# Five row buffers, a product of its own for the expert counts, and an earlier slot-table copy in the router of a hybrid diffusion step

## The chip, the cores and the metric

The kernel runs on one core of one Trainium2 chip. The metric is the device time of one execution in microseconds (us). All data are float32.

## The reference

The reference is one inference step of a two-layer backbone (DEPTH = 2) over 640 tokens of width 1024: 128 prompt tokens and 512 latent tokens, in five tiles of 128. A layer has modulated norms, an input projection into attention, a gated recurrence and a Fourier mix, an output projection, and then the part that matters here: a router that picks one group of four and two experts of its four for every token, and a mixture of 16 gated MLPs.

```python
def _hier_moe(h, w_gr, b_gr, w_er, b_er, w_gate, w_up, w_down):
    t = h.reshape(B * L, D)
    lg = (jnp.einsum('td,dg->tg', t, w_gr) + b_gr)
    pg = softmax(lg)
    g_idx = jnp.argmax(lg, axis=-1)
    g_w = take_along_axis(pg, g_idx)
    le = (jnp.einsum('td,de->te', t, w_er) + b_er).reshape(-1, N_GROUPS, EXPERTS_PER_GROUP)
    top_v, top_i = lax.top_k(le[chosen group], MOE_TOP_K)
    w2 = softmax(top_v) * g_w
    ...                                    # gate: w2 at the two chosen experts, 0 elsewhere
    for each expert e:
        hid = silu(t @ w_gate[e]) * (t @ w_up[e]) * gate[:, e]
        out = out + hid @ w_down[e]
```

## The kernel before

Each engine has its own program, written out in order; semaphores tie them together. TensorE (PE) multiplies, VectorE (DVE) and ScalarE (ACT) evacuate and plan, GpSimd (POOL) issues the gathers, SyncE (SP) issues the weight loads.

The mixture is computed on gathered rows. A token has two choices, so there are 1280 assignments; each expert's assignments are padded to blocks of 64 slots, and 18 tiles (MT) of 128 slots are worked off in a loop. To do so the router makes a plan on the chip, once per layer:

- TensorE forms the logits (L1863, L1867). DVE (L1316 to L1359) picks group and experts and leaves one-hot rows `both` (signal `rt_m`, first of three), their sum over the five token tiles in `rt[:, 380:396]` (second), and the arguments of the softmaxes (third).
- TensorE transposes the normed activations `hT` into token rows, one tile t at a time (L1875); ACT copies each into `hrow` (L908) and sends it to `h_rows` in HBM (L911). `hrow` has two buffers, so tile t waits until the store of tile t - 2 has landed (L907). SP issues the load of expert 0's down weights, and behind it in its queue (in layer 0 also behind the sixth modulation product) those of experts 2 and 3, once all five copies are made (`hr_sb`, L458).
- TensorE counts: a triangular product gives each assignment its rank (L1885, L1887), a product with ones the total of each expert (L1889). One signal `rk_ps` stands behind both. DVE then works out tiles and slots (L1363 to L1391), which TensorE turns into the slot table `slot_tok`, the token of every slot, with ten products (L1896, signal `tb_ps`).
- Meanwhile DVE works out where each tile's experts lie (L1396 to L1408, signal `rt_ok`), then copies the slot table out of PSUM (L1415, signal `tb_ok`). POOL waits for `tb_ok` and for all stores of `hrow`, and gathers the rows of tile 0 (L620). TensorE transposes them (L1916); ACT and DVE copy them (`half_x`) and copy the second expert's weights (`copy_gate_up`); then `gate_up` starts (L1931, L1933).

In layer 0 alone TensorE also computes the next layer's modulation in this stretch: six products of `cond` with streamed weights (`ada_product`, L1554, 8 matmuls shown as 16 records each), each evacuated by ACT into `mrow` and turned into columns (`ada_columns`, L1561, 4 records). Products 0 and 1 run ahead; the columns of 0 and 1 stand ahead of the ranks, products 2 and 3 with their columns between the ranks and the table, products 4 and 5 with theirs behind it. ACT loads its Silu table (L920) only behind the sixth evacuation. TensorE then waits for `mods_half`, which DVE signals after L1426 (`modulation_rows`), before it goes on to `slots_in(0)`; this wait guards the PSUM banks that the products and columns used, until `down(0)` writes them.

Of the kernel before, what the change touches and what calls it, by code (L numbers as in the profile page):

```python
# [180 lines left out]
def nth(l, n, i, ways=2):  # L181

    return l * ((n + ways - 1 - i % ways) // ways) + i // ways + 1
# [35 lines left out]
def build_program(nc, A, C, outs):  # L219
    y_prompt, y_sample, o_ck, o_cv, o_sf, o_sb = outs  # L220
    ctx = ExitStack()
    with ctx:
# [75 lines left out]
        yb = scr_flat[:, 0:2048].rearrange("p (b d) -> p b d", b=2)  # L298
        hrow = scr_flat[:, 0:2048].rearrange("p (b d) -> p b d", b=2)
        y1 = pT_flat[:, 0:TT * D].rearrange("p (t d) -> p t d", t=TT)  # L300
# [6 lines left out]
        def bank(b, n=512, off=0):  # L307
            return ps[:, b * 512 + off:b * 512 + off + n]
# [328 lines left out]
        def _(act):  # L637
# [136 lines left out]
            for l in range(DEPTH):  # L774
# [128 lines left out]
                for t in range(TT):  # L903
                    n = l * TT + t
                    act.wait_ge(hr_ps, n + 1)
                    if nth(l, TT, t) > 1:
                        act.wait_ge(hr_out[t % 2], 16 * (nth(l, TT, t) - 1))  # L907
                    A_(hrow[:, t % 2, :].rearrange("t (k p) -> t k p", k=KC),  # L908
                       ps[:, 1024 * (t % 2):1024 * (t % 2) + D].rearrange("t (p k) -> t k p", k=KC), ACT.Copy).then_inc(hr_sb, 1)
                    act.wait_ge(hr_sb, n + 1)  # L910
                    act.dma_start(h_dram[t * P:(t + 1) * P, :], hrow[:, t % 2, :]).then_inc(hr_out[t % 2], 16)  # L911

# [86 lines left out]
        def _(dve):  # L999
# [127 lines left out]
            for l in range(DEPTH):  # L1127
# [232 lines left out]

                dve.wait_ge(rk_ps, l + 1)
                cnt, ntl, inc, exc = R(640, 16), R(656, 16), R(672, 16), R(100, 16)
                seq(V.tensor_scalar(cnt, bank(6, 16, 80), 1.0 / TS, None, ALU.mult))  # L1363
                begun = scr_flat[:, 5120:5120 + 16 * MAX_NT].rearrange("p (e j) -> p e j", j=MAX_NT)
# [4 lines left out]
                seq(V.tensor_tensor(exc, inc, ntl, ALU.subtract))  # L1369

                pos = R(210, 80)
                seq(V.scalar_tensor_tensor(pos.rearrange("p (t e) -> p t e", t=TT),
# [17 lines left out]
                for c in range(2):  # L1390
# [9 lines left out]
                                    K["tileno"][:, TN_STEP:TN_STEP + NE - 1].unsqueeze(1).to_broadcast([P, 2 * MT, NE - 1]), ALU.mult))  # L1400
                seq(V.tensor_reduce(where, cmp[:, :, 0:NE - 1], AX_X, ALU.add))
                V.tensor_scalar(tile_at, where, float(EXPERT_AT[0]), None, ALU.add)
                V.tensor_scalar(second_no, holder[:, 1::2], float(NE * l + 1), None, ALU.add)
# [9 lines left out]

                dve.wait_ge(tb_ps, l + 1)
                V.tensor_copy(slot_tok[:], bank(6, MT, P)).then_inc(tb_ok, 1)  # L1415

                dve.wait_ge(rt_e, 2 * (l + 1))
# [6 lines left out]
                seq(V.tensor_tensor(wgt[:, :, 1], R(375, 5), R(360, 5), ALU.mult))  # L1424
                if l + 1 < DEPTH:
                    modulation_rows(l + 1, 0, 0, ADA_EARLY).then_inc(mods_half, 1)  # L1426

# [25 lines left out]

                dve.wait_ge(rt_ok, l + 1)
                copy_gate_up(0)
                half_x(0)
                for i in range(MT + 1):
                    if i < MT:
                        n = l * MT + i
                        dve.wait_ge(gu_s, n + 1)  # L1460
                        if i >= 1:
                            dve.wait_ge(ht_ps, n)
                        V.tensor_tensor(hid, bank(2 + i % 2, DE, DE), sg, ALU.mult).then_inc(hid_ok, 1)  # L1463
                    if i + 1 < MT:
                        half_x(i + 1)
                        copy_gate_up(i + 1)
                    if i >= 1:
                        j = (i - 1) % 2
                        dve.wait_ge(dn_ps, l * MT + i)
                        if nth(l, MT, i - 1) > 1:  # L1470
                            dve.wait_ge(y_out[j], 16 * (nth(l, MT, i - 1) - 1))
                        V.tensor_copy(yb[:, j, :], ps[:, 2048 + 1024 * j:2048 + 1024 * j + D]).then_inc(dn_sb, 1)
                    if i < MT:
                        copy_down(i)
# [25 lines left out]
        def _(pe):  # L1500
# [84 lines left out]
            for l in range(DEPTH):  # L1585
# [283 lines left out]

                for t in range(TT):  # L1870
                    n = l * TT + t
                    if t >= 2:
                        pe.wait_ge(hr_sb, n - 1)
                    for k in range(KC):
                        last = nc.tensor.transpose(ps[:, 1024 * (t % 2) + k * P:1024 * (t % 2) + (k + 1) * P],  # L1875
                                                   hT[:, k, t * P:(t + 1) * P], ident[:])
                    last.then_inc(hr_ps, 1)
                if l + 1 < DEPTH:
                    pe.wait_ge(lg_sb, l + 1)
                    ada_columns(l + 1, 0, 0)  # L1880
                    ada_columns(l + 1, 0, 1)

                pe.wait_ge(rt_m, 3 * l + 1)
                both = rt[:, 560:640]
                mm(bank(6, 80), tri[:], both, start=True, stop=False, skip_group_check=True)  # L1885
                for t in range(1, TT):
                    mm(bank(6, 80 - 16 * t, 16 * t), ones[:], both[:, 0:80 - 16 * t], start=False, stop=(t == TT - 1), skip_group_check=True)  # L1887
                pe.wait_ge(rt_m, 3 * l + 2)
                mm(bank(6, 16, 80), ones[:], rt[:, 380:396], start=True, stop=True).then_inc(rk_ps, 1)  # L1889
                if l + 1 < DEPTH:  # L1890
                    ada(l + 1, ada_row_next, 2, 4)

# [5 lines left out]
                if l + 1 < DEPTH:  # L1898
                    ada(l + 1, ada_row_next, 4, ADA_EARLY)
                    pe.wait_ge(mods_half, l + 1)  # L1900


# [43 lines left out]
                def down(i, at_a):  # L1946

                    n, j = l * MT + i, i % 2
                    w_a = wx[:, bass.ds(at_a + 4096, 2048)].rearrange("p (c n) -> p c n", c=2)
                    w_b = copy_dn.rearrange("p (c n) -> p c n", c=2)  # L1950
                    pe.wait_ge(ht_sb, n + 1)
                    if i >= 2:
                        pe.wait_ge(dn_sb, n - 1)
                    pe.wait_ge(dn_cp, n + 1)
                    for half in range(2):
                        out, cols = bank(4 + 2 * j + half), slice(512 * half, 512 * half + 512)
                        for c in range(2):
                            mm(out[0:TS, :], hidT[:, c * P:c * P + TS], w_a[:, c, cols], start=(c == 0), stop=(c == 1))  # L1958
                            last = mm(out[TS:P, :], hidT[:, c * P + TS:c * P + P], w_b[:, c, cols], start=(c == 0), stop=(c == 1))  # L1959
                    last.then_inc(dn_ps, 1)  # L1960
# [63 lines left out]
```

## Time and profile before

| | |
|---|---|
| median of three runs | 1642.86 us (1640.24 to 1645.13) |
| the profiled execution, its own time | 1642.17 us |
| its span, first to last instruction | 1640.1 us |
| granted TensorE clock, mean | 0.953 |
| PE / DVE / ACT / POOL busy | 1447.2 / 668.2 / 463.7 / 305.2 us |
| chain that ended last, share of PE | 75% |

The two router stretches lie at about 538 to 568 us (layer 0) and 1342 to 1375 us (layer 1) of the span. A row of the timeline has its start, its length, engine and line, and in brackets how long the engine had been idle and what released it. L646 is the line of ACT's helper for every activation, so its rows are told apart by their tiles and times.

### The profile page before, as it was taken

The numbers are of one execution on the slowest core, as the hardware profiler recorded it, in microseconds if no ns is written. First come the engines' busy times: TensorE is split into PE (matmuls) and PEld (weight loads), VectorE is DVE, ScalarE is ACT, GpSimd is POOL, SyncE is SP. The second block draws the span as 40 slices with busy tenths as digits, with TensorE's granted clock in tenths as the row PEclk, the third lists the DMA queues.
The fourth block names the chain that finished last, engine by engine and source line by source line (L and its number), as shares of the span: only waits on it lengthen the run. The fifth ranks groups of instructions, "written<-read, shape, count | busy, mean of one in ns | idle before, by whom it ended". The sixth has DMA issues, their size and how long they took to land.

```text
span 1640.1 us, 22216 instructions
## 1 busy us (share of the span) xinstructions
PE 1447.2 (88%) x8446; PEld 826.6 (50%) x8446; DVE 668.2 (41%) x1238; ACT 463.7 (28%) x774; POOL 305.2 (19%) x291
## 2 busy tenths in 40 slices
PE   5999989888899879999768999898789975999994
PEld 4556566676654523333245565676675542333333
DVE  1251126576513423343234612475871143334344
ACT  2232116523102322222123312363321032222222
POOL 4000009733100100000100000495430001000002
PEclk9999999989999899999869999999999996999997
DMA  8932110045033699971491211104151038899305
GB/s 233 356 89 78 52 53 4 29 128 134 2 128 123 224 370 375 346 268 39 166 334 26 52 53 50 56 1 130 50 112 52 1 127 321 316 388 353 136 39 218
DMA packets 125567, 246.44 MB, mean 150 GB/s; under 512 B 23744, under 2 KB 98040, under 8 KB 112920
## 3 DMA queue, kind: packets, MB, share of 16 engines
q1 hardware_dynamic: 106352, 187.49, 34.0%
q0 software_dynamic: 9088, 29.92, 5.2%
q10 hardware_dynamic: 10024, 27.61, 4.3%
q8 instruction: 70, 1.15, 0.3%
q14 instruction: 33, 0.27, 0.0%
HBM read 217.74 MB, written 27.26 MB: 149 GB/s over the span
## 4 chain that ended last, share of the span: by engine, by line
PE 75%; DVE 8%; ACT 5%; DMA 5%; POOL 3%; issue 3%; ACTq 0%; DVEq 0%; SPq 0%; POOLq 0%
PE ps L1510 23%; PE ps L1931 16%; PE ps L1958 8%; PE ps L1554 5%; ACT scr L646 3%; PE ps L1630 3%; POOL scr L579 3%; PE ps L1765 3%; DMA ring<-in_w_ada_dram 2%; PE ps L1916 2%; PE ps L1825 2%; PE ps L1690 1%; DVE hT L1274 1%; PE ps L1653 1%; PE ps L1788 1%
## 5 line engine op out<-in xcount | busy, mean ns | idle before, releaser
L1931 PE MATMUL ps<-wx,hT 128*64 x576 | 264.2, 613 | 15.5 <-ACT wx L646 13.0
L1510 PE MATMUL ps<-hT,ring 128*128 128x512 f32 x960 | 265.2, 438 | 8.4 <-ACT hT L646 7.0
L1933 PE MATMUL ps<-wx,hT 128*64 128x512 f32 x576 | 264.2, 613 | 0.0
L1510 PEld LDWEIGHTS ps<-hT,ring 128*128 128x128 f32 x960 | 147.8, 193 | 128.2 <-issue 126.6
L1931 PEld LDWEIGHTS ps<-wx,hT 128*64 128x64 f32 x576 | 78.1, 141 | 171.1 <-issue 167.6
L1510 PE MATMUL ps<-pT,ring 128*128 128x512 f32 (+1 forms) x512 | 138.8, 434 | 0.0
L1958 PE MATMUL ps<-wx,i_tok 128*64 x288 | 132.9, 605 | 5.0 <-DVE scr L1452 5.0
L579 POOL TENSOR_SCALAR scr<-scr,st 128x640 f32<-128x640 f32 (+1 forms) x80 | 128.8, 1632 | 42.8 <-DVE st L1147 42.7
L1959 PE MATMUL ps<-scr,i_tok 128*64 128x512 f32 x288 | 132.9, 605 | 0.0
L1554 PE MATMUL ps<-ring,cond 128*32 128x256 f32 x768 | 108.2, 433 | 23.0 <-DMA ring<-in_w_ada_dram 12.0
L620 POOL DMA_INDIRECT scr<-h_rows,slot_tok x28 | 27.5, 982 | 509.5 <-PE ps L1916 232.0
L646 ACT ACTIVATE scr<-scr 128x640 f32<-128x640 f32 (+2 forms) x122 | 84.4, 714 | 124.6 <-POOL scr L613 52.1
L646 ACT ACTIVATE i_tok<-ps 128x256 f32<-128x256 f32 (+1 forms) x74 | 29.7, 401 | 311.2 <-PE ps L1933 252.9
L1510 PEld LDWEIGHTS ps<-pT,ring 128*128 128x128 f32 x512 | 77.4, 191 | 61.2 <-issue 61.2
L1463 DVE TENSOR_TENSOR i_tok<-ps,i_tok 128x256 f32<-128x256 f32 x36 | 15.3, 424 | 207.4 <-ACT i_tok L646 207.4
L571 POOL TENSOR_TENSOR scr<-pT,c_cosT 128x512 f32<-128x512 f32 x10 | 12.7, 1268 | 398.9 <-DVE pT L1115 398.9
L1765 PE MATMUL ps<-scr,hT 64*128 64x128 f32 x960 | 70.5, 294 | 12.4 <-DVE hT L1226 10.5
L646 ACT ACTIVATE wx<-wx 128x2048 f32 x36 | 68.8, 1911 | 38.3 <-issue 25.9
L1554 PEld LDWEIGHTS ps<-ring,cond 128*32 128x32 f32 x768 | 45.8, 122 | 65.0 <-issue 23.0
L1933 PEld LDWEIGHTS ps<-wx,hT 128*64 128x64 f32 x576 | 78.1, 141 | 0.0
L1958 PEld LDWEIGHTS ps<-wx,i_tok 128*64 128x64 f32 x288 | 37.0, 138 | 74.8 <-issue 74.8
L1297 DVE SCALAR_TENSOR_TENSOR xT<-ps,mods,xT 128x128 f32<-128x128 f32 (+1 forms) x32 | 16.1, 546 | 142.6 <-PE ps L1510 142.6
(247 smaller groups left out, 2117.8 us busy)
## 6 DMA issues: line engine op xcount, KB each, us to landing
ring<-in_w_ada_dram SPq DMA_DIRECT2D x48, 1024.0 KB, 5.6
wx<-in_w_gate_dram SPq DMA_DIRECT2D x32, 1024.0 KB, 6.1
wx<-in_w_up_dram SPq DMA_DIRECT2D x32, 1024.0 KB, 9.4
wx<-in_w_down_dram SPq DMA_DIRECT2D x32, 1024.0 KB, 9.5
y_rows<-scr ACTq DMA_DIRECT2D x36, 512.0 KB, 8.3
ring<-in_w_in_dram SPq DMA_DIRECT2D x14, 1024.0 KB, 9.9
h_rows<-scr ACTq DMA_DIRECT2D x10, 512.0 KB, 2.6
c_dft_s<-const_dft_s_dram SPq DMA_DIRECT2D x2, 2048.0 KB, 14.1
```

Source lines behind the costliest of these rows:

```text
L579: nc.gpsimd.tensor_scalar(probs, probs, st[:, i % 3, 4 * b + 2:4 * b + 3], None, ALU.mult).then_inc(sc_norm, 1)
L646: return nc.scalar.activation(out, in_, f, **kw)
L1510: ins = mm(out[:, a:b], lhs, rhs[:, a:b], start=start, stop=stop, **kw)
L1554: last = mm(row[r, :], cond[:, 2 * k:2 * k + 32], w[:, k, :], start=(k < 2), stop=(k >= KC - 2))
L1630: last = mm(out[:, s * width:(s + 1) * width], hT[:, k, t * P:(t + 1) * P], w[:, k, a:a + width], start=(k == 0), stop=(k == KC - 1))
L1765: return mm(out[:, at:at + P], kk[hs, (i - 1) % 2, t * P:(t + 1) * P], scr[hs, 6 + (i - 1) % 2, t * P:(t + 1) * P], start=True, stop=True)
L1825: mm(wide, z[:, 1 + t, s, :], K["dft_s"][:, s, t, :], start=(i == 0), stop=(i == 7))
L1916: last = nc.tensor.transpose(ps[:, k * P:(k + 1) * P], xg[i % XB][:, k * P:(k + 1) * P], ident[:])
L1931: mm(bank(2 + j)[0:TS, :].rearrange("p (w n) -> p w n", w=2), xk[:, j, k, 0:TS], w_a[:, :, k, :], start=(k == 0), stop=(k == KC - 1))
L1933: last = mm(bank(2 + j)[TS:P, :].rearrange("p (w n) -> p w n", w=2), xk[:, j, k, TS:P], copy_gu[:, :, k, :], start=(k == 0), stop=(k == KC ...
L1958: mm(out[0:TS, :], hidT[:, c * P:c * P + TS], w_a[:, c, cols], start=(c == 0), stop=(c == 1))
L1959: last = mm(out[TS:P, :], hidT[:, c * P + TS:c * P + P], w_b[:, c, cols], start=(c == 0), stop=(c == 1))
```

## The change

- `hrow` gets five buffers: two as before, three in `pT`, at the place where `copy_gu` is written later. The wait of L907 goes. DVE's first `copy_gate_up` now waits for all stores of `hrow`.
- On TensorE the order becomes: rows of tiles 0 to 3; the counts, into PSUM bank 5 with a signal of their own; the ranks, with a second signal; rows of tile 4; in layer 0 the columns of 0 and 1 and product 2; the table; in layer 0 the columns of 2, then products 3 to 5 with their columns. DVE waits for the counts alone, and for the ranks only ahead of `pos`.
- DVE copies the slot table ahead of `tile_at`, in the middle of the plan, and no longer behind it.
- DVE's `modulation_rows` moves behind `half_x(0)`, and TensorE's wait for it from ahead of `slots_in(0)` to `down(0)`.

```diff
-        hrow = scr_flat[:, 0:2048].rearrange("p (b d) -> p b d", b=2)
+        hrow = [scr_flat[:, D * t:D * t + D] for t in range(2)] + [pT_flat[:, 6144 + D * t:6144 + D * t + D] for t in range(TT - 2)]
@@ ACT
                     act.wait_ge(hr_ps, n + 1)
-                    if nth(l, TT, t) > 1:
-                        act.wait_ge(hr_out[t % 2], 16 * (nth(l, TT, t) - 1))
@@ DVE
-                dve.wait_ge(rk_ps, l + 1)
+                dve.wait_ge(rk_ps, 2 * l + 1)
-                seq(V.tensor_scalar(cnt, bank(6, 16, 80), 1.0 / TS, None, ALU.mult))
+                seq(V.tensor_scalar(cnt, bank(5, 16), 1.0 / TS, None, ALU.mult))
...
+                dve.wait_ge(rk_ps, 2 * l + 2)
                 pos = R(210, 80)
...
                 seq(V.tensor_reduce(where, cmp[:, :, 0:NE - 1], AX_X, ALU.add))
+                dve.wait_ge(tb_ps, l + 1)
+                V.tensor_copy(slot_tok[:], bank(6, MT, P)).then_inc(tb_ok, 1)
                 V.tensor_scalar(tile_at, where, float(EXPERT_AT[0]), None, ALU.add)
...
-                dve.wait_ge(tb_ps, l + 1)
-                V.tensor_copy(slot_tok[:], bank(6, MT, P)).then_inc(tb_ok, 1)
...
-                if l + 1 < DEPTH:
-                    modulation_rows(l + 1, 0, 0, ADA_EARLY).then_inc(mods_half, 1)
...
                 dve.wait_ge(rt_ok, l + 1)
+                all_of(dve, hr_out, l, TT, 16)
                 copy_gate_up(0)
                 half_x(0)
+                if l + 1 < DEPTH:
+                    modulation_rows(l + 1, 0, 0, ADA_EARLY).then_inc(mods_half, 1)
@@ TensorE
-                for t in range(TT):
+                def rows_out(t):
...
+                for t in range(TT - 1):
+                    rows_out(t)
+
+                pe.wait_ge(rt_m, 3 * l + 2)
+                mm(bank(5, 16), ones[:], rt[:, 380:396], start=True, stop=True).then_inc(rk_ps, 1)
+                pe.wait_ge(rt_m, 3 * l + 1)
+                both = rt[:, 560:640]
+                mm(bank(6, 80), tri[:], both, start=True, stop=False, skip_group_check=True)
+                for t in range(1, TT):
+                    last = mm(bank(6, 80 - 16 * t, 16 * t), ones[:], both[:, 0:80 - 16 * t], ...)
+                last.then_inc(rk_ps, 1)
+                rows_out(TT - 1)
                 if l + 1 < DEPTH:
                     pe.wait_ge(lg_sb, l + 1)
                     ada_columns(l + 1, 0, 0)
                     ada_columns(l + 1, 0, 1)
...
-                if l + 1 < DEPTH:
-                    ada(l + 1, ada_row_next, 2, 4)
+                    ada_product(l + 1, 0, 2, ada_row_next(2), before + 2)
...                                        # the table's ten products
                 last.then_inc(tb_ps, 1)
                 if l + 1 < DEPTH:
-                    ada(l + 1, ada_row_next, 4, ADA_EARLY)
-                    pe.wait_ge(mods_half, l + 1)
+                    ada_columns(l + 1, 0, 2)
+                    ada(l + 1, ada_row_next, 3, ADA_EARLY)
@@ TensorE, in down(i)
+                    if i == 0 and l + 1 < DEPTH:
+                        pe.wait_ge(mods_half, l + 1)
```

## Rows read from the trace of the kernel before

**Rows 1.** The page: engine shares of the chain that ended last.

```profile
PE 75%; DVE 8%; ACT 5%; DMA 5%; POOL 3%; issue 3%; ACTq 0%; DVEq 0%; SPq 0%; POOLq 0%
```

**Rows 2.** The chain, layer 0: start us, us, what.

```profile
541.61 2.64 DMA h_rows<-scr
...
549.92 5.87 PE ps L1554 x32
...
556.87 2.34 PE ps L1896 x20
559.21 3.58 PE ps L1554 x32
562.78 1.09 PE ps L1561 x8
...
570.10 0.83 PE ps L1931
...
573.05 0.42 PE ps L1931
```

**Rows 3.** Timeline, layer 0: start, length, engine, line, tiles, [idle before, releaser].

```profile
544.73 0.29 DVE L1357 TENSOR_REDUCE scr<-scr 128x16 f32<-128x80 f32 x1
...
545.41 1.09 PE L1875 MATMUL ps<-c_ident,hT 128*128 128x128 f32 x8 [1.25 <-ACT scr L646]
...
547.70 1.80 PE L1887 MATMUL ps<-scr,c_ones 128*128 128x64 f32 x8
...
549.96 0.17 DVE L1363 TENSOR_SCALAR scr<-ps 128x16 f32<-128x16 f32 x1 [4.66 <-PE ps L1889]
...
551.31 0.24 DVE L1372 SCALAR_TENSOR_TENSOR scr<-scr,ps 128x80 f32<-128x80 f32 x1
...
560.38 1.07 POOL L620 DMA_INDIRECT scr<-h_rows,slot_tok  x1 [138.54 <-DVE slot_tok L1415]
...
565.03 1.06 PE L1916 MATMUL ps<-c_ident,scr 128*128 128x128 f32 x8 [1.17 <-DMA scr<-h_rows,slot_tok]
...
566.34 0.58 ACT L646 ACTIVATE hT<-ps 128x512 f32<-128x512 f32 x1
...
566.82 0.68 DVE L1433 COPY hT<-ps 128x512 f32<-128x512 f32 x1
...
567.70 0.67 PE L1931 MATMUL ps<-wx,hT 128*64 x1 [1.61 <-DVE hT L1433]
```

**Rows 4.** Stretches, layer 0: length; busy PE, PEld, DVE, ACT, POOL; clock, DMA, GB/s.

```profile
548.00:550.00 2.00, 2.00 (x12) 1.96 (x13) 0.04 (x1) 1.34 (x3) 0.00 (x0) 0.50 0.50 199
...
554.00:556.00 2.00, 2.00 (x17) 0.92 (x13) 2.00 (x4) 0.16 (x1) 0.00 (x0) 0.87 0.52 215
...
568.00:570.00 2.00, 2.00 (x8) 0.62 (x6) 0.00 (x0) 0.00 (x0) 0.00 (x0) 0.54 0.99 406
```

**Rows 5.** The chain, layer 1.

```profile
1355.37 6.83 DMA h_rows<-scr
...
1362.95 9.08 DMA scr<-h_rows,slot_tok
1372.16 1.96 PE ps L1916 x8
```

**Rows 6.** Timeline, layer 1.

```profile
1348.56 0.29 DVE L1357 TENSOR_REDUCE scr<-scr 128x16 f32<-128x80 f32 x1
...
1350.36 1.00 PE L1887 MATMUL ps<-scr,c_ones 128*128 128x64 f32 x8
...
1351.62 0.17 DVE L1363 TENSOR_SCALAR scr<-ps 128x16 f32<-128x16 f32 x1 [2.48 <-PE ps L1889]
...
1354.32 1.02 ACT L646 ACTIVATE scr<-ps 128x1024 f32<-128x1024 f32 x1 [3.64 <-DMA h_rows<-scr]
...
1356.64 4.45 PE L1896 MATMUL ps<-v_tok,i_tok 128*128 128x18 f32 x20 [5.06 <-DVE i_tok L1391]
```

**Rows 7.** A stretch inside the table's product, layer 1; columns as in rows 4.

```profile
1358.00:1360.00 2.00, 2.00 (x11) 2.00 (x10) 1.91 (x3) 0.00 (x0) 0.00 (x0) 0.50 0.99 403
```

More of the change, by code:

```diff
@@ L905, in _ @@
                     act.wait_ge(hr_ps, n + 1)
-                    if nth(l, TT, t) > 1:
-                        act.wait_ge(hr_out[t % 2], 16 * (nth(l, TT, t) - 1))
-                    A_(hrow[:, t % 2, :].rearrange("t (k p) -> t k p", k=KC),
+                    A_(hrow[t].rearrange("t (k p) -> t k p", k=KC),
                        ps[:, 1024 * (t % 2):1024 * (t % 2) + D].rearrange("t (p k) -> t k p", k=KC), ACT.Copy).then_inc(hr_sb, 1)
                     act.wait_ge(hr_sb, n + 1)
-                    act.dma_start(h_dram[t * P:(t + 1) * P, :], hrow[:, t % 2, :]).then_inc(hr_out[t % 2], 16)
+                    act.dma_start(h_dram[t * P:(t + 1) * P, :], hrow[t]).then_inc(hr_out[t % 2], 16)
                 act.wait_ge(rt_m, 3 * (l + 1))
@@ L1877, in _ @@
                     last.then_inc(hr_ps, 1)
+                for t in range(TT - 1):
[6 more added lines that the diff above has]
+                for t in range(1, TT):
+                    last = mm(bank(6, 80 - 16 * t, 16 * t), ones[:], both[:, 0:80 - 16 * t], start=False, stop=(t == TT - 1), skip_group_check=True)
+                last.then_inc(rk_ps, 1)
+                rows_out(TT - 1)
                 if l + 1 < DEPTH:
@@ L1881, in _ @@
                     ada_columns(l + 1, 0, 1)
[L1883 to L1889, printed above, removed]
-                if l + 1 < DEPTH:
-                    ada(l + 1, ada_row_next, 2, 4)
+                    ada_product(l + 1, 0, 2, ada_row_next(2), before + 2)
                 for i in range(TOPK * TT):
```

## The prediction

> **What bounds the kernel now.** I read the page first: three quarters of the chain that ended last are TensorE [rows 1], so a change that touches only the router can be worth only what its two stretches of some 30 us hold beside TensorE's own work. Then I read the chain in each stretch, then the timeline around each of its links, then the granted clock. The two layers are bound by different things, and the reader should see that before any sum is made.
>
> In layer 0 the chain from 549.92 on is TensorE without a break: two modulation products (5.87 us), the table (2.34), two more products (3.58), the last columns [rows 2]. The stretch from 548 shows it busy 2.00 of 2.00 us [rows 4]. DVE stands 4.66 us for the counts [rows 3], but that isn't what ends last: the mixture can't start before the sixth product is done, since ACT's table load, copies and `half_x` stand behind its evacuation, and DVE's behind the last columns.
>
> In layer 1 there are no products. The chain is the store of tile 4 (issued 1355.37, landed after 6.83 us), the first gather (issued 1362.95, 9.08 us) and TensorE's transposes at 1372.16 [rows 5]. What starts it is ACT's copy of tile 4 at 1354.32, which had waited 3.64 us for an older store to free its buffer [rows 6].
>
> **Layer 1, step by step.** The wait for the buffer goes. What then holds tile 4 is its new place behind the ranks. The sum of the one-hot rows ends at 1348.85 (1348.56 + 0.29). The count product has no row of its own with nothing in front of it; from the end of the ranks to DVE's start it took 0.26 us here (1350.36 + 1.00 to 1351.62) [rows 6] and 0.46 in layer 0 (549.50 to 549.96) [rows 3], with its weights loaded ahead. I take 0.6 with the signal, bounds 0.3 and 0.8. So DVE has the counts at 1349.45, not 1351.62: 2.2 us earlier. The ranks (1.00 for the four products with ones, some 0.3 for the triangular one) end at about 1350.75. DVE needs 1.35 us from the counts to `pos` (549.96 to 551.31) [rows 3] and arrives at 1350.8, so the second wait costs nothing; were the ranks at the lower clock, as in layer 0 (1.80 for the four), it would cost about 0.7. The rows of tile 4 take 1.09, ACT's copy 1.02: the store is issued at about 1352.9, 2.4 us earlier than 1355.37. SP's seven weight loads hang on the same signal and move with it, so the store meets the same crowd: landed at 1359.8, the gather issued at 1360.5, the transposes at 1369.7. Gain 2.4 us.
>
> Does the slot table become late instead? It was made in 4.45 us from 1356.64 [rows 6]; 2.2 earlier it is ready at 1358.9 and copied at 1359.1, still ahead of the store. DVE, which reaches the new wait at about 1358.0, stands there 0.9 us and delays `rt_ok` by that and the copy. Cover: the gather lands 10 us later. Bounds: 0, if the stores of tiles 2 and 3, now closer ahead, and the loads keep tile 4's store from landing sooner; and 3.4, if the store took only the 2.64 us of the first [rows 2], for then the slot table at 1359.1 and the 0.45 us to the gather set it. I take 2.4, since its neighbours are those of the row.
>
> "DMAs issued from the SP (Sync), ACT (Scalar) and POOL (GPSIMD) queues all run on the same 16 DMA engines and interleave", says the Trainium skill, page Trainium Kernel Development and Optimization, section Key Constraints. The trace bears that out: 6.83 us with the loads beside it against 2.64 without; by that rule alone, with bytes ahead of it unchanged, the lower end of this range would be the nearer one.
>
> **Layer 0, step by step.** The counts reach DVE at about 545.6 (544.73 + 0.29 + 0.6) and not at 549.96, 4.4 us earlier, and the ranks no longer wait behind tile 4 and two sets of columns. Everything DVE plans moves up by 4 us or so. But TensorE has the same work to do: tile 4's rows, the columns, four products, the table. Only its idle time can go. That was 1.25 us ahead of tile 4's rows [rows 3], from 544.16 on. Now it waits from 544.16 to about 545.1 for the sum: 0.3 us less. Behind that I find no wait to remove: the table's inputs come 4 us earlier too, in time for a table that has one product ahead of it and no longer two. So the sixth product ends 0.3 us earlier, if every piece runs at the speed it had.
>
> Behind it, moving `modulation_rows` and its wait matters. Before, the product ended at 562.79 (559.21 + 3.58) [rows 2]; ACT evacuated it, loaded its table, and was through with `half_x` at 566.92 (566.34 + 0.58); DVE had to take the modulation rows first and ended its `half_x` at 567.50 (566.82 + 0.68), and `gate_up` began 0.20 later [rows 3]. Now DVE's weight copy runs before, under the products, and DVE's `half_x` waits only for TensorE's transposes, which come right behind the columns at about 563.6 rather than at 565.03. ACT then ends last: 0.58 us gained. `modulation_rows` itself (one instruction) lies under `gate_up`, and `down(0)`, behind 16 pairs of matmuls, finds it done. Without that cover it would cost what it saved.
>
> The earlier slot table (about 557 in place of 560) gives nothing by itself: the gather that was issued at 560.38 had landed by 565.03 [rows 3], so the new one lands at about 562, before TensorE gets to it. The stores without their waits give nothing either: tile 4's copy, behind ranks that end at 547 plus 1.09, starts near 548.1, where it was. DVE's first weight copy may now fall on POOL's later gathers; only tile 0's is waited for, so nothing.
>
> Sum for layer 0: 0.3 + 0.6 = 0.9 us, with the clock as it was.
>
> **The clock, which is the real unknown.** In layer 0 it stood at the lower of its two levels (0.50, 1.2 GHz) in the stretch from 548 and came back to 2.4 GHz in that from 554 (mean 0.87) [rows 4], after two products in a row. Before it fell TensorE had done little but transposes and small products. Two products took 5.87 us mostly at the lower level and 3.58 at the full one; the table took 2.34 at the full one [rows 2] and 4.45 in layer 1 [rows 6], where the clock stayed at 0.50 with TensorE busy throughout [rows 7]. Now only one product stands ahead of the table. So in the new order the pieces between 548 and 563 may run at other levels than before, and both ends must be priced. If the clock never falls: 2.29 from the products and 0.80 from the ranks (1.80 against 1.00), 3.1 in all. If it falls and stays low up to the sixth product: the table costs 2.1 more, and the four products 14.3 (8 x 1.79) against 9.45, 4.9 more, 7.0 in all. A partial loss is as likely as a partial gain: one product more may run full ahead of the table, or one more slowly behind it. And `gate_up(0)` began just before the clock fell for some 3.4 us [rows 4], with pairs at 0.83 in place of 0.42 [rows 2], a loss of 1.7 us that a later or denser start may spare. I take zero for the clock.
>
> The Trainium skill, page TensorE: Matmul & The Clock Gate, Part 1, puts it that the half rate is the state of an idle or little-used engine and sustained matmul activity releases it. By that rule the table's ten small products, now only one product in, would break the activity that brought the clock back. The trace agrees as far as layer 1's table goes; it is the last rival below.
>
> **The sum.** 2.4 + 0.9 = 3.3 us. The profiled execution took 1642.17 (2.1 us around a span of 1640.1), so 1638.9 by its own time; it lies 0.7 under the median of the runs shown, and from the median it is 1639.5, which I give. A change under 0.3%, 4.9 us, can hardly be told from none for this kernel.
>
> **Rivals.**
> - *The clock holds up in layer 0* (it doesn't fall, or returns with product 2): 3.1 to 3.5 us more, total 6.5 to 6.8, 1636.1. For: less idle time and a shorter run of small products ahead of product 2. Against: the makeup of that stretch is nearly what it was. 25%.
> - *The store is not sooner home in layer 1*: that layer gives 0 to 1, total 0.9 to 1.9, 1641.5. For: DMA is crowded, and an older store alone held tile 4 back 3.64 us. Against: the first bytes are on their way 2.4 us sooner. 15%.
> - *The table breaks the run of products in layer 0* and the clock stays low behind it. Slower than before as soon as more than 3.3 us is lost, about the table and two products; with all of them 7.0 - 3.3 = 3.7, 1646.6; only if `gate_up(0)` runs low throughout too (its other 12 pairs, 12 x 0.42 = 5.0) is it 8.7, 1651.6. For: the table doesn't raise the clock. Against: three products in a row now stand behind it, where two in a row sufficed. 12%, of which 5% beyond 0.3%.
> - *As forecast*, each step within 1.5 us: 48%, 1637.5 to 1641.5.
>
> Range: from the first rival with layer 1 at its best (3.4) and a bit of spread, 1634.5, to a partly lost clock, 1644.5. Faster by over 0.3% (under 1637.9): the first rival and the forecast's lower edge, 0.32. Slower: 0.06. Within: 0.62.
>
> **What would show it.** In the changed profile: ACT's copies of the rows without a wait for a store in either layer; DVE at the counts near 545.6 and 1349.4; tile 4's store in layer 1 issued near 1352.9 and the first transposes of the mixture there 2.4 us sooner after the logits; in layer 0 `gate_up` released by ACT and no longer by DVE, 0.9 us sooner after the logits; the table's product longer than 2.34 us if the clock broke. The prediction is wrong if the sixth product of layer 0 moves by more than 2 us either way, which would be the clock, or if the gather of layer 1 waits for the slot table.

## The result, and the profile after

The changed kernel took 1631.01 us (median of 9 runs, 1626.91 to 1635.68) against 1640.15 for the kernel before on the same chips (9 runs, 1634.61 to 1645.13): ratio 0.9947, 95% interval 0.9928 to 0.9966. It is faster, by 9.1 us, where 3.3 was forecast; the time lies below the range of the prediction (1634.5 to 1644.5). Three more batches gave ratios of 0.9987 (0.997 to 1.0004), 0.9968 (0.9952 to 0.9984) and 0.9954 (0.9934 to 0.9974). Over all four batches, the median of 42 runs is 1631.6 and that of 105 runs of the kernel before is 1637.3: 5.7 us, or 0.35%. The first batch was at the lucky end.

The yardstick in what follows is the stretch from DVE's copy of the logits (L1316 before, L1314 after) to the first matmul of `gate_up`. In the kernel before the copies started here (start, length, engine, line):

```profile
539.60 0.26 DVE L1316 COPY scr<-ps 128x100 f32<-128x100 f32 x1 [4.32 <-PE ps L1867]
...
1343.45 0.26 DVE L1316 COPY scr<-ps 128x100 f32<-128x100 f32 x1 [4.84 <-PE ps L1867]
```

With `gate_up` at 567.70 [rows 3] and 1375.03 that is 28.1 us in layer 0 and 31.6 in layer 1. The timeline of layer 0 in the changed kernel:

```profile
534.39 0.26 DVE L1314 COPY scr<-ps 128x100 f32<-128x100 f32 x1 [4.32 <-PE ps L1866]
...
539.85 0.40 PE L1883 MATMUL ps<-scr,c_ones 128*128 128x16 f32 x2 [0.91 <-DVE scr L1355]
...
540.28 0.17 DVE L1361 TENSOR_SCALAR scr<-ps 128x16 f32<-128x16 f32 x1 [0.20 <-PE ps L1883]
...
541.21 1.07 PE L1875 MATMUL ps<-c_ident,hT 128*128 128x128 f32 x8
...
543.19 1.92 PE L1553 MATMUL ps<-ring,cond 128*32 128x256 f32 x16
...
545.31 2.41 PE L1900 MATMUL ps<-v_tok,i_tok 128*128 128x18 f32 x20 [0.20 <-DVE i_tok L1390]
...
548.18 3.65 PE L1553 MATMUL ps<-ring,cond 128*32 128x256 f32 x32
...
552.29 1.92 PE L1553 MATMUL ps<-ring,cond 128*32 128x256 f32 x16
...
557.76 0.58 ACT L646 ACTIVATE hT<-ps 128x512 f32<-128x512 f32 x1
...
558.48 0.64 PE L1934 MATMUL ps<-wx,hT 128*64 x1 [1.54 <-ACT hT L646]
```

DVE waits 0.20 us for the counts, not 4.66 [rows 3]. Product 2 takes 1.92 us, the table 2.41 and products 3 to 5 3.65 + 1.92: each at the full clock, while the two products ahead of the table had taken 5.87 [rows 2]. The stretch is 24.1 us, 4.0 shorter. The clock, read in the middle of it (columns as in rows 4), was full where TensorE works on the products, and it didn't fall once from the logits' copy to `gate_up`. Behind that it did: in each of the 20 profiles of this document it fell once more, 25 to 39 us after the logits' copy (28.6 in the kernel before, 35.6 in this one), and the mixture of layer 0 took 234.3 us in both, so the 1.7 us that `gate_up(0)` lost to it weren't spared. The middle of the stretch:

```profile
550.00:552.00 2.00, 2.00 (x21) 0.99 (x17) 1.32 (x9) 0.51 (x2) 0.70 (x1) 1.00 0.00 0
```

Layer 1, first the timeline, then the chain:

```profile
1331.50 0.26 DVE L1314 COPY scr<-ps 128x100 f32<-128x100 f32 x1 [4.96 <-PE ps L1866]
...
1337.39 0.17 DVE L1361 TENSOR_SCALAR scr<-ps 128x16 f32<-128x16 f32 x1 [0.20 <-PE ps L1883]
...
1340.61 1.02 ACT L646 ACTIVATE pT<-ps 128x1024 f32<-128x1024 f32 x1 [2.85 <-PE ps L1875]
...
1342.57 4.45 PE L1900 MATMUL ps<-v_tok,i_tok 128*128 128x18 f32 x20 [1.99 <-DVE i_tok L1390]
...
1347.13 0.18 DVE L1402 CAST slot_tok<-ps 128x18 int32<-128x18 f32 x1 [0.95 <-PE ps L1900]
```

```profile
1341.67 6.80 DMA h_rows<-pT
...
1349.21 8.34 DMA scr<-h_rows,slot_tok
1357.69 1.95 PE ps L1919 x8
```

The chain is the one of [rows 5], store, gather, transposes; what ACT's copy of tile 4 waits for is now TensorE. `gate_up` starts at 1360.56, 29.1 us after the logits' copy: 2.5 shorter.

The two stretches give 6.5 of the 9.8 us by which this profile's span (1630.3) is shorter. The rest lies where the change has no instruction: 5.2 ahead of the logits of layer 0, 2.7 from `gate_up` in layer 0 to the logits' copy in layer 1 (nearly all of it between the last `down` of layer 0 and the transpose of the cached keys in layer 1), less 4.7 lost in the mixture of layer 1 and behind it.

### The profile page after: what moved, and what is told of

It is laid out like the page before. It is cut to its first block, busy times and chain, and to the rows that moved or that the text cites. A ratio compares the mean times of both kernels' runs of the same rounds, so it can differ in the third digit from the quotient of the medians.

```text
span 1630.3 us, 22213 instructions
## 1 busy us (share of the span) xinstructions
PE 1437.0 (88%) x8446; PEld 817.6 (50%) x8446; DVE 667.9 (41%) x1238; ACT 463.8 (28%) x774; POOL 304.5 (19%) x291
## 4 chain that ended last, share of the span: by engine, by line
PE 74%; DVE 9%; ACT 5%; DMA 4%; POOL 3%; issue 3%; ACTq 1%; SPq 0%; DVEq 0%; POOLq 0%
PE ps L1509 23%; PE ps L1934 16%; PE ps L1963 8%; PE ps L1553 5%; PE ps L1629 3%; POOL scr L579 3%; ACT scr L646 3%; PE ps L1764 3%; DMA ring<-in_w_ada_dram 2%; PE ps L1919 2%; PE ps L1824 2%; PE ps L1689 1%; DVE hT L1272 1%; PE ps L1652 1%; PE ps L1787 1%
## 5 line engine op out<-in xcount | busy, mean ns | idle before, releaser
L1553 PE MATMUL ps<-ring,cond 128*32 128x256 f32 x768 | 100.9, 410 | 26.3 <-DMA ring<-in_w_ada_dram 15.7
L646 ACT ACTIVATE wx<-wx 128x2048 f32 x36 | 68.8, 1911 | 38.2 <-issue 25.8
```

Of the source, the lines that this page charges most:

```text
L646: return nc.scalar.activation(out, in_, f, **kw)
L1553: last = mm(row[r, :], cond[:, 2 * k:2 * k + 32], w[:, k, :], start=(k < 2), stop=(k >= KC - 2))
```

## The experiments

The lengths of the two stretches, and where in layer 0 the clock fell and rose again ahead of `gate_up` (us after the logits' copy), in every profile taken:

| kernel | layer 0 | clock down in layer 0 | layer 1 |
|---|---|---|---|
| before | 28.1 | 8.1 to 14.9 | 31.6 |
| aa (before again) | 31.4 | 8.1 to 15.0, 18.4 to 25.2 | 31.1 |
| fill | 28.5 | 15.0 to 21.8 | 31.1 |
| rows | 25.6 | 8.2 to 11.6, again from 25.3 | 30.0 |
| split | 25.1 | 15.0 to 18.4 | 29.8 |
| changed, full, full2, full3 | 24.1 each | none | 29.1, 28.7, 28.9, 28.6 |
| two, slot | 24.1, 24.1 | none | 31.7, 30.1 |
| mods | 24.8 | none | 28.3 |
| best | 25.8 | 14.9 to 18.3, again from 25.1 | 29.4 |
| best14 | 24.1 | none | 28.0 |
| late | 24.4 | none | 28.1 |
| warm, warm2, warm3 | 28.3, 26.0, 26.0 | 0.4 to 3.8, 14.0 to 20.9 and again from 27.7; 15.1 to 18.5 and again from 25.4; 15.0 to 18.4 and again from 25.2 | 28.7, 29.5, 28.3 |
| prod3 | 27.0 | 15.0 to 21.8 | 30.5 |
| behind | 29.2 | 11.7 to 18.5, again from 28.7 | 30.0 |

The medians can hardly tell the variants apart. On one chip the changed kernel had 1633.10 us, `rows` 1633.08, `late` 1633.45 and `prod3` 1633.95; on a second it had 1630.48, `two` 1633.14 and `slot` 1633.10; on a third 1629.48 and `split` 1632.17. What a single move does is read from the stretches, with one profile of each variant (three of `warm`).

### The whole change again, and the kernel before against itself

> The changed kernel once more, for a second profile and more runs. Theory A (the clock held up in layer 0 by the new order): from the logits' copy to the first matmul of gate_up in layer 0 some 24 us again, against 28.1 before, the clock at full until gate_up; layer 1 some 29 against 31.5; ratio about 0.995. Rival B (the order is worth 3.3 us and the rest of the 9 us was scatter between executions and where the clock happened to fall): layer 0 near 27, ratio about 0.998.

> The changed kernel a third time, beside the two kernels below on the same chip. By the stretches seen so far (router of layer 0: 24.1 twice against 28.1, 31.4 and 28.5 in the old order; layer 1: 28.6 and 29.1 against 31.1 to 31.5) the change is worth 5 to 7 us where the clock holds and 3 where it falls: ratio 0.996 to 0.998. In its profile the clock holds through the router of layer 0 (theory A) or falls in it (rival B: chance).

> The changed kernel on the same chip, for the comparison, and a fourth profile. Theory A: layer 0's stretch 24.1 us, the clock full from the logits' copy to gate_up, as in all profiles of this order so far; rival B (chance) would have it fall here sooner or later. Ratio to before 0.996 to 0.998.

Measured: 0.9987, 0.9968, 0.9954, with the intervals above. Layer 0 took 24.1 us in all four profiles, with the clock at full up to `gate_up`, as theory A had it. The first of the three ratios alone is that of rival B (0.998): the gain of the stretch came back each time, the 9 us of the first comparison did not.

> The kernel before against itself. Ratio 1.000; its interval shows what the measurement can tell. Its profile is a second look at where the clock falls in the router of layer 0: if a fall there belongs to the old order (theory A), this one takes 27 to 28 us from the logits' copy to gate_up as well; if the fall is a matter of the execution (rival B), it may be missing, and the stretch takes 25.

Measured: 1.0014 (0.9991 to 1.0037). The same kernel lost 3.3 us more in layer 0 than in its first profile: two falls, and both pairs of products and part of the table slow.

```profile
538.30 0.26 DVE L1316 COPY scr<-ps 128x100 f32<-128x100 f32 x1 [4.32 <-PE ps L1867]
...
548.49 5.99 PE L1554 MATMUL ps<-ring,cond 128*32 128x256 f32 x32
...
555.49 3.39 PE L1896 MATMUL ps<-v_tok,i_tok 128*128 128x18 f32 x20
...
558.81 5.95 PE L1554 MATMUL ps<-ring,cond 128*32 128x256 f32 x32
...
569.70 0.64 PE L1931 MATMUL ps<-wx,hT 128*64 x1 [2.41 <-DVE hT L1433]
```

So a fall ahead of the products belongs to the old order (at 8 us in both profiles of it, and in that of `rows` below), and how much it costs is a matter of the execution: 28.1 or 31.4.

### Which move holds the clock

Five buffers alone (in the kernel before):

```diff
-        hrow = scr_flat[:, 0:2048].rearrange("p (b d) -> p b d", b=2)
+        hrow = [scr_flat[:, D * t:D * t + D] for t in range(2)] + [pT_flat[:, 6144 + D * t:6144 + D * t + D] for t in range(TT - 2)]
-                    if nth(l, TT, t) > 1:
-                        act.wait_ge(hr_out[t % 2], 16 * (nth(l, TT, t) - 1))
...
                 dve.wait_ge(rt_ok, l + 1)
+                all_of(dve, hr_out, l, TT, 16)
```

> The kernel before with the five row buffers alone (and DVE's wait for the stores ahead of its first weight copy). Layer 1: tile 4's store no longer late, so the slot table sets the gather; the ranks come 0.5 us earlier, so that gate_up begins about 1.3 us sooner after the logits' copy. Layer 0: TensorE loses about 1 us of idle time ahead of tile 4's rows; theory A allows the clock to hold for 3 us more, rival B gives 1 us. Total 2 us (ratio 0.9985), or 5 (0.997) if the clock holds.

Measured: 0.9982 (0.9964 to 1.0000). Layer 1 gave 1.6 us against the first profile of the kernel before and 1.1 against the second, where 1.3 was forecast, with the gather now released by the slot table:

```profile
1353.23 1.01 POOL L620 DMA_INDIRECT scr<-h_rows,slot_tok  x1 [136.22 <-DVE slot_tok L1413]
```

In layer 0 the clock still fell at 8.2, but came back at 11.6.

Tile 4's rows behind the ranks and counts (in the kernel before):

```diff
-                for t in range(TT):
+                for t in range(TT - 1):
+                    rows_out(t)
...                                        # columns 0 and 1, ranks, counts
+                rows_out(TT - 1)
                 if l + 1 < DEPTH:
                     ada(l + 1, ada_row_next, 2, 4)
```

> The kernel before with one thing changed: the rows of tile 4 behind the ranks and counts, no longer ahead of them (two row buffers, one signal, products 2 and 3 ahead of the table as before). Theory A in its sharper form: the transposes of tile 4 break up the long run of small products (columns, ranks, counts) ahead of product 2, and the clock holds there: layer 0's stretch 25 us, not 28 to 31. If instead it falls as in the old order (27 us or more), the place of tile 4's rows isn't what holds it. Ratio 0.997 to 1 (one round only).

Measured: 0.9962 (0.9937 to 0.9987) in eight runs, 25.1 us in layer 0. Products 2 and 3 ran at full clock:

```profile
543.52 1.07 PE L1876 MATMUL ps<-c_ident,hT 128*128 128x128 f32 x8
544.52 3.65 PE L1554 MATMUL ps<-ring,cond 128*32 128x256 f32 x32
...
549.18 2.41 PE L1901 MATMUL ps<-v_tok,i_tok 128*128 128x18 f32 x20
551.51 5.33 PE L1554 MATMUL ps<-ring,cond 128*32 128x256 f32 x32
```

The fall at 8 is gone. A new one at 15, behind columns and table, makes products 4 and 5 take 5.33 in place of 3.65. This one move gives much of the gain, in its one profile.

The same order in the changed kernel undone (tile 4's rows ahead of the counts again):

```diff
-                for t in range(TT - 1):
+                for t in range(TT):
                     rows_out(t)
...
                 last.then_inc(rk_ps, 1)
-                rows_out(TT - 1)
```

> The changed kernel with the rows of tile 4 ahead of the counts again, all else kept. Layer 1: counts 1 to 1.5 us later than in the changed kernel, the store 1.5 earlier, so that the slot table sets the gather: about 1 us of the 2.4 lost. Layer 0: the same work on TensorE, its wait for the sum filled by tile 4's rows: theory A says as the changed kernel or 0.5 better (24 us), rival B says it depends on the execution. Ratio to before 0.995 to 0.9965.

Measured: 0.9981 (0.9964 to 0.9997). Its own profile held the clock (24.4), but the three of the kernels `warm` below, which have the same order in layer 0, fell at 14.0 to 15.1, at the end of the table or just behind it, with 1.1 us of idle time ahead of the table. In layer 1 it is the shortest without fillers: 28.1, where I had expected a loss of 1 us. The store, 1.2 to 2.4 us earlier than in the changed kernel, is home before the slot table is made, and the gather starts at 16.3 and not at 16.5 to 17.7.

Product 3 back ahead of the table:

```diff
-                    ada_product(l + 1, 0, 2, ada_row_next(2), before + 2)
+                    pe.wait_ge(cnt_ok, l + 1)
+                    ada(l + 1, ada_row_next, 2, 4)
...                                        # the table
-                    ada_columns(l + 1, 0, 2)
-                    ada(l + 1, ada_row_next, 3, ADA_EARLY)
+                    ada(l + 1, ada_row_next, 4, ADA_EARLY)
```

> The changed kernel with product 3 back ahead of the table (with a signal from DVE that the counts are read, since both lie in PSUM bank 5). TensorE's work is the same, so by theory A layer 0 takes 24 us here too, within 0.5, if the clock holds; where the clock falls, two products in a row ahead of the table should bring it back sooner than one. The slot table comes 1.9 us later, which should cost nothing. Ratio as the changed kernel within 0.001. If the move of product 3 is what gained, it is 3 us slower (0.997).

Measured: 0.999 (0.9971 to 1.001); 27.0 us where 24 was forecast, the clock down from 15.0 to 21.8. It fell 1.5 us into the table, with two products at full clock and their columns just ahead and no idle time between them:

```profile
550.89 3.65 PE L1554 MATMUL ps<-ring,cond 128*32 128x256 f32 x32
554.46 1.15 PE L1561 MATMUL ps<-sel,mrow 64*128 64x2 f32 x8
555.54 3.08 PE L1902 MATMUL ps<-v_tok,i_tok 128*128 128x18 f32 x20
558.55 6.27 PE L1554 MATMUL ps<-ring,cond 128*32 128x256 f32 x32
```

My last rival had feared the table between product 2 and product 3; here it was the order with both ahead that fell. In it the columns stand ahead of the table, as in `split` and `fill`, which also fell 15.0 us after the logits' copy, under the table or at its end. But this is one profile, of the slowest execution but one (1642.24, median 1633.95), and `best`, in the changed kernel's own order, fell at 14.9 as well, behind its table.

Product 2 behind the table too:

```diff
-                    ada_product(l + 1, 0, 2, ada_row_next(2), before + 2)
...                                        # the table
-                    ada_columns(l + 1, 0, 2)
-                    ada(l + 1, ada_row_next, 3, ADA_EARLY)
+                    ada(l + 1, ada_row_next, 2, ADA_EARLY)
```

> The changed kernel with product 2 behind the table too, so that TensorE has only small products and 2 us of idle time from the rows of tile 4 to product 2. Theory A: the clock falls there (at 10 to 15 us after the logits' copy) and comes back under the products; layer 0's stretch takes 24.1 + 2 for the idle time + 2 to 4 for the clock, 28 to 30 us. Rival B: 26 us unless chance has it fall.

Measured: 29.2 us, one run at 1636.39. The clock fell 11.7 after the logits' copy, after columns, 2.05 us of idle time and the first matmuls of the table; the stretches are those of that place:

```profile
544.70 3.81 PE L1899 MATMUL ps<-v_tok,i_tok 128*128 128x18 f32 x20 [2.05 <-DVE i_tok L1390]
```

```profile
544.00:546.00 2.00, 1.30 (x10) 1.30 (x10) 2.00 (x3) 0.00 (x0) 0.00 (x0) 0.86 0.64 184
546.00:548.00 2.00, 2.00 (x11) 2.00 (x11) 1.90 (x4) 0.00 (x0) 0.00 (x0) 0.50 1.01 422
```

This is the one forecast of a fall that was made for a certain place and came true there, in one profile.

Two matmuls of 512 columns in the gaps ahead of tiles 3 and 4, in the kernel before, layer 0:

```diff
                     n = l * TT + t
+                    if l == 0 and t >= 3:
+                        mm(bank(5), ident[:], hT[:, 0, 0:512], start=True, stop=True)
```

> The kernel before with two more matmuls of 512 columns in layer 0 (their product is read by nobody) in the two gaps that TensorE has ahead of the rows of tiles 3 and 4. It needs them in idle time, so they cost at most 0.5 us. If density ahead of the ranks decides whether the clock falls (theory A), the stretch of layer 0 takes 25 us with the clock at full in place of 28.1. Rival B: no different from the kernel before, 28 us in one execution and 25 in another. Total within 0.2% of before either way.

Measured: 1.0003 (0.9983 to 1.0024). Half a hit: no fall at 8, products 2 and 3 in 3.65 us, but a fall at 15.0 took it back (28.5). Falls at 15 came in five kernels, each of another order in layer 0.

### The parts beside the clock

DVE's modulation rows and TensorE's wait for them in their old places:

```diff
                 copy_gate_up(0)
                 half_x(0)
-                if l + 1 < DEPTH:
-                    modulation_rows(l + 1, 0, 0, ADA_EARLY).then_inc(mods_half, 1)
...                                        # back behind wgt; on TensorE the wait ahead of slots_in(0)
```

> The changed kernel with DVE's modulation rows and TensorE's wait for them back in their old places. Both theories: in layer 0 the gate_up of tile 0 starts 0.6 us later after the sixth product than in the changed kernel (4.9 us, not 4.3), released by DVE and no longer by ACT. Layer 1 unchanged. Ratio 0.0004 above that of the changed kernel, below what can be told.

Measured: 0.997 (0.9952 to 0.9988), 24.8 us, 0.8 more than the changed kernel, with `gate_up` released by DVE:

```profile
556.02 0.58 ACT L646 ACTIVATE hT<-ps 128x512 f32<-128x512 f32 x1
...
556.59 0.69 DVE L1431 COPY hT<-ps 128x512 f32<-128x512 f32 x1
...
557.47 0.64 PE L1935 MATMUL ps<-wx,hT 128*64 x1 [2.24 <-DVE hT L1431]
```

Two row buffers again in the changed kernel (the diff of the five buffers, backwards):

> The changed kernel with two row buffers again (ACT waits for the older store; DVE's extra wait gone). Layer 1: tile 4's copy waits again for the store of tile 2, some 3 us, so that the gather falls back by 2 us or so: stretch 30.5 to 31. Layer 0: tile 4's copy isn't on the path: 24 us if the clock holds. Ratio 1 to 2 us worse than the changed kernel. If the buffers are what keeps TensorE dense enough for the clock in layer 0, it falls there, 27 us or more.

Measured: 0.9978 (0.9961 to 0.9995). Layer 1 went back to 31.7 us, all that the change had gained there, since ACT stands again for a store and the gather behind it:

```profile
1335.27 1.02 ACT L646 ACTIVATE scr<-ps 128x1024 f32<-128x1024 f32 x1 [3.06 <-DMA h_rows<-scr]
...
1344.03 1.75 POOL L620 DMA_INDIRECT scr<-h_rows,slot_tok  x1 [136.81 <-DMA h_rows<-scr]
```

The slot table's copy at its old place:

```diff
-                dve.wait_ge(tb_ps, l + 1)
-                V.tensor_copy(slot_tok[:], bank(6, MT, P)).then_inc(tb_ok, 1)
                 V.tensor_scalar(tile_at, where, float(EXPERT_AT[0]), None, ALU.add)
...                                        # back behind slot_i
```

> The changed kernel with the slot table copied at its old place, behind the plan. Layer 1: the copy would come 0.5 to 1 us later than now (near 16.1 after the logits' copy, not 14.5 to 15.6), but the gather waits for tile 4's store until 16.4 to 17.7: stretch 28.5 to 29.5 as now. Layer 0: the gather is no longer far ahead: issued 17.0 after the logits' copy and not 16.4 to 16.9, still in time. No difference that can be told from the changed kernel.

Measured: 0.9971 (0.9952 to 0.9991). 24.1 and 30.1 us; the copy started at 1350.71, and the gather waited for the store until 1352.30. The early copy is worth nothing while the store is last. That 30.1 lies above the forecast 29.5 has another source: the store was issued 10.2 us after the logits' copy, as in the first profile of the changed kernel, and the gather took 9.26 us where it took 8.34 there.

### The clock's price put to use in layer 1

`warm` is `late` with fillers; `best` and `best14` are the changed kernel with them, 11 and 14 behind the table:

```diff
                 rows_out(TT - 1)
+                if l + 1 == DEPTH:
+                    for i in range(3):
+                        mm(bank(4), ident[:], xT[:, 0, 0:512], start=True, stop=True)
...                                        # the table
                 last.then_inc(tb_ps, 1)
+                if l + 1 == DEPTH:
+                    for i in range(14):
+                        mm(bank(4), ident[:], xT[:, 0, 0:512], start=True, stop=True)
```

> The changed kernel with tile 4's rows ahead of the counts, and in layer 1 alone 3 matmuls of 512 columns ahead of the table and 11 behind it, in time in which TensorE waits (their product is read by nobody). If the clock prices are right: the table in 2.4 us and not 4.45, so the slot table 1.2 us sooner (then DVE's plan sets it); the transposes 1.1 and not 1.95; gate_up of tile 0 at full clock, 7 pairs at 0.42 less, 2.9. In all 4 to 5 us, ratio to before 0.995 to 0.996. If the filler reaches past the gather's landing it costs up to 2 of them.

> The kernel with tile 4's rows ahead of the counts and filler matmuls in layer 1, again, beside the changed kernel on the same chip: if its 1628.2 against 1637.5 was no accident it is 2 to 3 us faster than the changed kernel here (in layer 1 the transposes take 1.06 and gate_up runs at full clock from the start), ratio to before 0.994 to 0.996. In layer 0 it is the late-rows order, where the clock fell in one profile of two.

> The changed kernel with filler matmuls of 512 columns in layer 1 alone: 3 ahead of the table, 11 behind it, in time in which TensorE waits (their product is read by nobody). Layer 0 as the changed kernel: 24.1 us, clock full throughout. Layer 1: the table in 2.4 us, gather near 16.5 after the logits' copy, transposes 1.06 and gate_up at full clock at once: the stretch 28 us and gate_up of tile 0 2 to 3 us shorter. In all 2 to 4 us under the changed kernel on the same chip, ratio to before 0.993 to 0.996.

Measured: warm 0.9943 (0.9922 to 0.9965) and 0.9953 (0.9931 to 0.9975), the second at 1628.75 beside 1630.48 of the changed kernel on its chip; best 0.9962 (0.9944 to 0.9979), 1631.45 beside 1629.48. So a kernel with 11 fillers came out 1.7 us better than the changed one once and 2.0 worse once. In `best` the fillers ended 2.9 us ahead of the gather, the clock fell 0.2 us after the transposes had begun, and most of them and the start of `gate_up` were slow again:

```profile
1358.97 1.75 PE L1925 MATMUL ps<-c_ident,scr 128*128 128x128 f32 x8 [2.92 <-DMA scr<-h_rows,slot_tok]
...
1361.64 1.11 PE L1940 MATMUL ps<-wx,hT 128*64 x1 [0.93 <-ACT hT L646]
```

> The changed kernel with 3 filler matmuls ahead of the table of layer 1 and 14, no longer 11, behind it. In the version with 11 the last filler ended some 3 us ahead of the gather's landing, the clock fell again at 27 us after the logits' copy, and gate_up of tile 0 ran at 1.2 GHz. With 14 it should be at full clock there (1.06 for the transposes, pairs at 0.42): 2 to 3 us under the version with 11, ratio to before 0.993 to 0.996.

> The kernel with tile 4's rows ahead of the counts and 3 + 11 fillers in layer 1 once more, on the same chip: ratio 0.994 to 0.996 as in both calls before. If it is no better than 0.9965, the changed kernel's pooled ratio, the fillers are worth nothing that can be told.

Measured: best14 1626.18 us, 0.9923 (0.9897 to 0.9948), the fastest of all; warm3 0.9934 (0.9911 to 0.9957). In `best14` the clock stayed at full in layer 1 from the logits' copy until 11.6 us after `gate_up` had begun:

```profile
1344.95 2.41 PE L1903 MATMUL ps<-v_tok,i_tok 128*128 128x18 f32 x20 [0.45 <-DVE i_tok L1390]
...
1347.20 12.26 PE L1907 MATMUL ps<-xT,c_ident 128*128 128x512 f32 x28
...
1360.00 1.06 PE L1925 MATMUL ps<-c_ident,scr 128*128 128x128 f32 x8 [0.54 <-DMA scr<-h_rows,slot_tok]
...
1361.99 0.64 PE L1940 MATMUL ps<-wx,hT 128*64 x1 [0.93 <-ACT hT L646]
```

Five profiles have fillers, and they agree on how far these must reach. With 0.54 us (`best14`), 0.28 (`warm`) and no idle time (`warm3`) ahead of the transposes these took 1.04 to 1.06 us and `gate_up` began at full clock; with 1.96 (`warm2`) and 2.92 (`best`) they took 1.79 and 1.75, and `gate_up` began at the lower level. In `warm` and `warm3` the clock did fall at 12.3, under the table, and was back at 19.1, under the fillers.

The mixture of layer 1, from this matmul to the last `down`, took 227.4 us in `best14` and 227.3 in `warm3`, against 229.6 to 231.5 in the four profiles of the changed kernel; but the kernel before, without fillers, took 228.2 and 231.6 in its two. The interval of best14 overlaps that of the changed kernel's own runs; it beats the kernel before beyond doubt, the changed kernel by 3 to 7 us as far as medians taken in different batches tell.

## Why the prediction was wrong

The forecast time was 1639.5, the measured one is 8.5 us lower. Of these, 2.7 lie in where the forecast started, the median of three runs (1642.86), which became 1640.15 with nine; 3.2 in the two stretches, which gave 6.5 where the sum had 3.3; and 2.6 outside them.

- **Layer 1, 2.4 us: right in mechanism, and in size partly by luck.** 2.5 in the profile, 2.0 to 3.0 over all pairs of profiles of both kernels (old order 31.1 to 31.6, new 28.6 to 29.1). The store was issued 10.2 us after the logits' copy where 11.9 had stood and 9.4 was forecast (the ranks ran partly at the low clock, 1.32 us for four, and tile 4's rows took 1.95), and landed after 6.80 as priced. That made the gather 1.8 us earlier; the other 0.7 came from its taking 8.34 and not 9.08, which the sum had held fixed. In the three later profiles the store was issued at 9.0, the gather was 2.8 to 3.0 us earlier and took 9.0 to 9.2. With the old buffers the whole gain vanished.
- **Layer 0 beside the clock, 0.9 us: right.** The sixth product ended 19.8 us after the logits' copy and not 23.2, more than the 2 us that the prediction had named as the sign of being wrong, and of the clock. Of these 3.4 us, 0.3 is the idle time and 3.1 the clock's price as worked out. From its end to `gate_up` it was 4.3 us and no longer 4.9, and undoing that move alone cost 0.8.
- **The clock: this step failed.** "I take zero for the clock" rested on "A partial loss is as likely as a partial gain". The runs showed otherwise: with TensorE's order of the changed kernel in layer 0 the clock held from the logits' copy to `gate_up` in eight profiles of nine (the four of the changed kernel, two, slot, mods, best14; best fell once), while both profiles of the kernel before, and that of `rows` with the same order, lost it at 8 us. In its place the runs showed 3.1 us. The first rival, given 25%, is what happened: 4.0 + 2.5 = 6.5 us. Its "against", that the makeup of the stretch was nearly what it was, misread the order. Before, columns, ranks and counts ran in one piece between tile 4's rows and product 2; now tile 4's transposes stand between ranks and columns, and product 2 between the columns and the table. `split` shows the first of these, `behind` the second, in one profile each; `prod3`, which fell with two products in that place, shows that a product there isn't enough. Which property of the order the clock follows, and by what chance it fell in `best`, stays open. And I had looked for the loss behind the table, though the rows showed only that its small products don't raise the clock, not that they let it fall.
- **The rest of the 9.1 us: outside the stretches, cause open.** Pooled, the gain is 5.7, a little under the 6.5 of the stretches. Outside them the same code took 293.5 to 301.9 us from the cached keys to the logits of layer 0, and 241.6 to 245.3 from the last `down` to the keys of layer 1. In the latter stage the main difference was the level of the clock at the last modulation product (3.58 or 1.88 us), and it may not be mere scatter: the longer time came in four of the five profiles of the kernel before and its variants (all but `rows`), and in two of the fifteen of the changed kernel and its variants (`mods`, `best14`). What sets which is drawn I haven't tried. The range, 5 us to each side, took in bounds of costs only, and nothing for medians that move by 3 us from batch to batch (1631.0, 1633.1, 1630.5, 1629.5 for one kernel).

## What to carry to other kernels

Price the order of TensorE's work as well as its amount: here runs of small products let the clock fall, with idle time among them or without, and one block of transposes or of wide matmuls put between them mostly held it. When a trace shows work at the low level just ahead of the change, its price belongs to the likeliest case if the change breaks up what preceded the fall, and not to zero by symmetry. Where TensorE must wait for a transfer, idle matmuls up to the landing can bring back the clock's price; to do so they had to reach up to it.

## What the runs showed of the hardware that was not expected

- Transposes held the full clock, and even released it. From the logits to tile 3's rows TensorE does little else, and the clock stayed at 1.00 there in layer 0 in 19 of 20 profiles. In the twentieth, `warm`, it was at 0.50 from 0.4 us after the logits' copy and came back at 3.8, with nothing but transposes between. Eight took 1.06 us at the full level and 1.95 at the lower.
- The table's small matmuls took 2.41 us at the full level and 4.45 at the lower, with TensorE recorded as busy all the while in either case; so a TensorE that is recorded as busy need not be at its full clock.
- In layer 0 the falls ahead of `gate_up` came 8.1 to 8.2 (three profiles), 11.7 (one), 14.0 (one), 14.9 to 15.1 (six) and 18.4 us (one) after the logits' copy, apart from those just ahead of it and the one at 0.4: different kernels fell at the same few distances.
- POOL's issue of a gather took 1.55 us and not 0.94 where DVE's copy of 128x2048 (1.28 us) ran beside it (tile 2's gather in layer 1 of the changed kernel); it wasn't on the path.
